# The up and down projections reordered so that token groups share weights, with the gated product as one GpSimd instruction

**Trace summary.** The page is one execution under the profiler, slowest core; times in us unless marked ns, Lnnn a source line. Parts: engine busy times, 40 slices in busy tenths (PEclk is TensorE's granted clock), DMA queues, the critical chain, the costliest instruction groups (busy, mean ns, idle before and its releaser), DMA issues.

```text
span 4305.1 us, 65040 instructions; the slowest of 8 cores (4288.1 to 4305.1 us)
## 1 busy us (share of the span) xinstructions
PE 3390.0 (79%) x21614; PEld 2107.0 (49%) x21685; DVE 2735.4 (64%) x4016; ACT 1483.2 (34%) x2520; POOL 1691.7 (39%) x2096
## 2 busy tenths in 40 slices
PE   3689998749997788779566989677888877798973
PEld 1355655426664555446333546444555544465542
DVE  4474545434427426542666797789788869969777
ACT  2245555432232123213332342334343434434231
POOL 0011102212246335434755453456354546636344
PEclk9899999869999899889888999899999999999997
DMA  9731221056777688776545766667766666676763
GB/s 180 110 64 42 46 45 39 27 113 118 133 146 178 113 164 169 136 137 124 133 88 98 115 101 116 122 121 145 128 106 108 104 132 134 142 119 100 113 130 82
DMA packets 189798, 486.64 MB, mean 113 GB/s; under 512 B 18968, under 2 KB 84760, under 8 KB 188440
## 3 DMA queue, kind: packets, MB, share of 16 engines
q0 software_dynamic: 90432, 325.66, 45.6%
q1 hardware_dynamic: 99040, 156.84, 14.5%
HBM read 742.59 MB, written 65.45 MB: 188 GB/s over the span
## 4 chain that ended last, share of the span: by engine, by line
PE 40%; DVE 18%; issue 13%; DMA 12%; POOL 10%; ACT 6%; DVEq 0%; POOLq 0%; SPq 0%; ACTq 0%
PE ps L574 19%; PE ps L386 6%; PE ps L653 5%; DMA h2S<-h2c 5%; POOL act L1641 4%; PE ps L606 4%; PE ps L393 2%; DVE cv L1331 2%; DVE cg L1322 2%; DVE up L1303 2%; DMA xt<-x 2%; DVE sums L1276 2%; PE ps L519 2%; ACT cg L893 2%; DMA src<-w_down 1%
## 5 line engine op out<-in xcount | busy, mean ns | idle before, releaser
L574 PE MATMUL ps<-bp,src 128*128 128x344 bf16 x5760 | 1002.3, 325 | 311.3 <-ACT cp L839 310.9
L574 PEld LDWEIGHTS ps<-bp,src 128*128 128x128 bf16 x5760 | 573.8, 102 | 684.5 <-issue 384.1
L574 PE MATMUL ps<-bp,sums 128*128 128x344 bf16 x4320 | 712.8, 316 | 46.6 <-DVE up L1303 40.1
L839 ACT ACTIVATE cp<-ps 128x344 f32<-128x344 f32 x756 | 333.5, 452 | 1189.4 <-PE ps L574 538.8
L1276 DVE TENSOR_TENSOR sums<-src 128x1024 bf16<-128x1024 bf16 (+1 forms) x504 | 599.8, 1190 | 37.7 <-DMA src<-w_down 21.2
L574 PEld LDWEIGHTS ps<-bp,sums 128*128 128x128 bf16 x4320 | 429.0, 100 | 285.6 <-issue 64.1
L574 PE MATMUL ps<-act,src 128*128 128x344 bf16 x2112 | 363.2, 322 | 96.4 <-ACT cp L839 92.6
L386 PE MATMUL ps<-hT,slabA 128*128 128x344 bf16 x2304 | 402.3, 318 | 18.6 <-ACT ub L741 12.6
L1189 DVE TENSOR_TENSOR T<-ps,cq 128x512 f32<-128x512 f32 (+4 forms) x360 | 216.3, 605 | 228.6 <-PE ps L448 154.2
L803 ACT ACTIVATE PT<-T,negc 128x512 bf16<-128x512 f32 (+4 forms) x360 | 234.4, 654 | 290.3 <-DVE T L1189 130.4
L1303 DVE TENSOR_TENSOR up<-ps,cp 128x344 f32<-128x344 f32 x396 | 197.0, 509 | 206.4 <-PE ps L574 105.8
(11 more groups left out here) (130 smaller groups left out, 4950.8 us busy)
## 6 DMA issues: line engine op xcount, KB each, us to landing
src<-w_up POOLq DMA_DIRECT2D x132, 768.0 KB, 8.1
src<-w_g POOLq DMA_DIRECT2D x48, 768.0 KB, 9.6
src<-w_down POOLq DMA_DIRECT2D x48, 768.0 KB, 7.3
src<-w_up POOLq DMA_DIRECT2D x132, 256.0 KB, 5.8
slabP<-w_ap POOLq DMA_DIRECT2D x48, 512.0 KB, 7.9
slabP<-w_out POOLq DMA_DIRECT2D x48, 512.0 KB, 5.8
xt<-x SPq DMA_DIRECT2D x6, 2752.0 KB, 27.3
xc<-x SPq DMA_DIRECT2D x48, 344.0 KB, 5.5
```

The costliest lines, as they stand in the source:

```text
L574: ins = e.matmul(bank(bk)[:, 0:TN], lhsT=wt[:, k * 128:(k + 1) * 128], rhs=rhs, start=(k == 0 and which in (1, 5, 2)), stop=(k == n - 1), ...
L839: e.activation(out=cp[m - 1][:], in_=bank(i % 2)[:, 0:TN], func=AF.Copy).then_inc(act_done, T.mark(act_done, (f"copy {m}", i)))
```

**Old kernel.**

| | before |
|---|---|
| lowest time of two runs | 4302.36 us |
| profiled execution, its time | 4307.03 us |
| its span | 4305.1 us |
| cores, spans | 4288.1 to 4305.1 us |
| granted TensorE clock, mean | 0.920 to 0.924 |
| PE / DVE / ACT / POOL busy | 79% / 64% / 34% / 39% |
| PE matmuls | 21614, 3390.0 us |
| DVE instructions | 4016, 2735.4 us |
| DMA | 486.64 MB, mean 113 GB/s |

**Reference program.**

```python
D_MODEL, D_FF = 2048, 5632
def causal_dwconv(a, conv_w, conv_b):
    L = a.shape[1]
    ap = jnp.pad(a, ((0, 0), (2, 0), (0, 0)))
    out = conv_b
    for j in range(3):
        out = out + ap[:, j:j + L] * conv_w[j]
    return out

def conv_ffn(h, w_up, conv_w, conv_b, w_down):
    a = causal_dwconv(h @ w_up, conv_w, conv_b)
    gate, val = jnp.split(a, 2, axis=-1)
    return (jax.nn.gelu(gate, approximate=True) * val) @ w_down
...
r = r + rmsnorm(mixer_block(rmsnorm(r, g1), ...), g1_post)
r = r + rmsnorm(conv_ffn(rmsnorm(r, g2), ...), g2_post)
```

**Patch.** Up weights are loaded and summed once for a set of units with the same channels: the first 11 for groups 0 and 1 together, then those 11 for group 2, then the other 33 for all three groups. All U units come first; then the D units, in two parts of 11 pairs for each group, with no flush between U and D. The operand of U stays on chip in four pieces per group, and VectorE makes the other three on chip. The activations are written to DRAM and read back for D. The down weights are cast once from DRAM to DRAM beside the U units; ScalarE issues their loads. The second tap of the value's convolution moves from ScalarE and GpSimd to VectorE. The product of gate and value is one GpSimd instruction for both token tiles; so is the halo copy.

```diff
-PARTS = ((0, 8), (8, 8), (16, 6))
+PART = 11
+EARLY = 11
 
 
 def all_units():
@@ -139,13 +140,13 @@
             steps.append(("unit", len(units)))
             units.append(("G", g, c, 0))
         steps += [("flush", len(units) - 1), ("wout", g)]
+    order = [(g, j) for j in range(EARLY) for g in range(2)] + [(2, j) for j in range(EARLY)]
+    order += [(g, j) for j in range(EARLY, NJ) for g in range(3)]
+    for g, j in order:
+        steps.append(("unit", len(units)))
+        units.append(("U", g, j, 0))
...
     for g in range(3):
-        for part, js in enumerate((range(0, 18), range(18, 34), range(34, 44))):
-            for j in js:
-                steps.append(("unit", len(units)))
-                units.append(("U", g, j, 0))
-            if part == 2:
-                steps.append(("flush", len(units) - 1))
+        for part in range(2):
             for op in range(8):
...
+def weight_sets():
+
+    of, members = [], []
+    for i, (k, g, a, b) in enumerate(UNITS):
+        same = k == "U" and i > U0 and UNITS[i - 1][2] == a
+        if not same:
+            members.append([])
+        members[-1].append(i)
+        of.append(len(members) - 1)
+    return of, members
...
+def sums_beside(i):
+
+    nxt = SET[i] + 1
+    if nxt >= NSET:
+        return nxt, (), (), ()
+    m, pos = len(MEMBERS[SET[i]]), i - MEMBERS[SET[i]][0]
+    if nxt == SD0:
+        return nxt, (), (), (1, 3, 2, 4) if pos == m - 1 else ()
+    if m == 1:
+        return nxt, (1, 3), (2, 4), ()
+    if m == 2:
+        return (nxt,) + (((1, 3), (), ()), ((2,), (4,), ()))[pos]
+    return (nxt,) + (((1,), (3,), ()), ((2,), (), ()), ((4,), (), ()))[pos]
...
-        first = INDEX["U", g + 1, 0, 0]
-        POST[first + 1] = (("C", g), "mean 1")
-        for c in range(16):
-            POST[first + 2 + c] = (("C", g), ("out", c))
+        first = INDEX["D", g + 1, 0, 0]
+        for n_, chunk in enumerate((range(0, 4), range(4, 6), range(6, 8), range(8, 10), range(10, 12), range(12, 14),
+                                    range(14, 16))):
+            POST[first + 1 + n_] = (("C", g), ("out" if n_ else "mean", chunk))
...
+        def load_down(i):
+
+            w = SET[i]
+            d = w - SD0
+            if d == 0:
+                p.wait_ge(pe_done, ("P", D0 - 2, 3))
+                p.wait_ge(got_wd, 15)
+            else:
+                p.wait_ge(pe_done, ("P", i - 3 if d >= 3 else D0 - 1, 4))
+                if d >= 3:
+                    p.wait_ge(dve_done, ("sum", w - 3, 4))
+            k, g, a, b = UNITS[i]
+            r = (a * 8 + b) * 128
+            e.dma_start(out=dsrc[d % 3][:], in_=wdS[r:r + 128, :]).then_inc(got_dsrc[d % 3],
+                                                                           T.mark(got_dsrc[d % 3], w, 16))
...
+        def d_pieces(f, vs):
+
+            p.wait_ge(got_act[f % 2], f)
+            for v in vs:
+                if f:
+                    if v != 5:
+                        p.wait_ge(pe_done, ("P", phase_unit(f - 1, 7), {3: 5, 4: 6, 6: 4}[v]))
+                else:
+                    p.wait_ge(pe_done, ("P", D0 - 3 if v == 3 else D0 - 2, 3))
+                before = {3: None, 5: 3, 4: 3, 6: 4}[v]
+                if before is not None:
+                    p.wait_ge(dve_done, ("d piece", f, before))
+                for r, k0, k1 in ((ra[f % 2], 0, 8), (rb[f % 2], 8, PART)):
+                    x = [r[:, :, u, :] for u in range(4)]
+                    dst, a, b = {3: (da[3][:, k0:k1, :], x[3], x[0]), 5: (x[3], x[2], x[3]),
+                                 4: (da[4][:, k0:k1, :], x[2], da[3][:, k0:k1, :]),
+                                 6: (da[6][:, k0:k1, :], x[1], da[4][:, k0:k1, :])}[v]
+                    ins = e.tensor_tensor(out=dst, in0=a, in1=b, op=ALU.subtract)
+                ins.then_inc(dve_done, T.mark(dve_done, ("d piece", f, v)))
...
         def conv_value(i):
             jv = NJ + UNITS[i][2]
-            p.wait_ge(pool_done, ("add v", i))
-            e.scalar_tensor_tensor(out=cv[:], in0=up[i % 2][1][:, 0:TW], scalar=cvec[:, C_CW0 + jv:C_CW0 + jv + 1],
-                                   in1=cv[:], op0=ALU.mult, op1=ALU.add).then_inc(
-                dve_done, T.mark(dve_done, ("conv v", i)))
-
-        def act_pieces(i):
-
-            if i is None or UNITS[i][2] % 2 == 0:
-                return
-            g, j = UNITS[i][1:3]
-            A = act[pair_slot(g, j // 2)]
-            p.wait_ge(pool_done, ("act", g, j, 1))
-            for v, x0, x1, before in ((5, 2, 3, None), (3, 3, 0, None), (4, 2, 3, 3), (6, 1, 4, 4)):
-                if before is not None:
-                    p.wait_ge(dve_done, ("act", g, j - 1, before))
-                e.tensor_tensor(out=A[:, v, :], in0=A[:, x0, :], in1=A[:, x1, :], op=ALU.subtract).then_inc(
-                    dve_done, T.mark(dve_done, ("act", g, j - 1, v)))
+            u, c = up[i % 2], cv[i % 2][:].rearrange("p t n -> p (t n)")
+            p.wait_ge(act_done, ("tap 2v", i))
+            e.scalar_tensor_tensor(out=c, in0=u[:, 1, 1:1 + TW], scalar=cvec[:, C_CW1 + jv:C_CW1 + jv + 1], in1=c,
+                                   op0=ALU.mult, op1=ALU.add).then_inc(dve_done, T.mark(dve_done, ("tap 1v", i)))
+            p.wait_ge(dve_done, ("tap 1v", i))
+            e.scalar_tensor_tensor(out=c, in0=u[:, 1, 0:TW], scalar=cvec[:, C_CW0 + jv:C_CW0 + jv + 1], in1=c,
+                                   op0=ALU.mult, op1=ALU.add).then_inc(dve_done, T.mark(dve_done, ("conv v", i)))
...
-        def add_value(i):
-            p.wait_ge(act_done, ("tap 1v", i))
-            e.tensor_tensor(out=cv[:], in0=cv[:], in1=tv[:], op=ALU.add).then_inc(
-                pool_done, T.mark(pool_done, ("add v", i)))
...
+        def activated(i):
 
             g, j = UNITS[i][1:3]
-            A = act[pair_slot(g, j // 2)]
-            b = before_pair(g, j // 2)
-            if b is not None:
-                p.wait_ge(pe_done, ("P", INDEX["D", b[0], b[1], 7], 3))
             p.wait_ge(act_done, ("gelu", i))
             p.wait_ge(dve_done, ("conv v", i))
-            for t, v in enumerate(((0, 3), (1, 2))[j % 2]):
-                ts = slice(t * TN, (t + 1) * TN)
-                e.tensor_tensor(out=A[:, v, :], in0=cg[j % 2][:, ts], in1=cv[:, ts], op=ALU.mult).then_inc(
-                    pool_done, T.mark(pool_done, ("act", g, j, t)))
+            if j % 2 == 0 and j:
+                p.wait_ge(put_act[g], (g, j // 2 - 1))
+            elif j == 0 and g == 2:
+                p.wait_ge(put_r1, 2)
+                p.wait_ge(dve_done, ("h2", 2, 7))
+            dst = staging[g][:, 1:3, :] if j % 2 else staging[g][:, 0:4:3, :]
+            e.tensor_tensor(out=dst, in0=cg[i % 2][:], in1=cv[i % 2][:], op=ALU.mult).then_inc(
+                pool_done, T.mark(pool_done, ("act", i)))
+
+        def halo(i):
+
+            g, j = UNITS[i][1:3]
+            if i >= U0 + 2:
+                p.wait_ge(dve_done, ("conv g", i - 2))
+                p.wait_ge(dve_done, ("conv v", i - 2))
+            else:
+                p.wait_ge(pe_done, ("mix", 2, 15, 1))
+            if g == 0:
+                ins = e.memset(up[i % 2][:, :, 0:2], 0.0)
+            elif follows(i):
+                p.wait_ge(dve_done, ("c22", i - 1))
+                p.wait_ge(dve_done, ("c12", i - 1))
+                ins = e.tensor_copy(out=up[i % 2][:, :, 0:2], in_=up[(i - 1) % 2][:, :, TW:TW + 2])
+            else:
+                p.wait_ge(pool_done, ("kept", INDEX["U", 1, j, 0]))
+                ins = e.tensor_copy(out=up[i % 2][:, :, 0:2], in_=carry[:, :, j, :])
+            ins.then_inc(pool_done, T.mark(pool_done, ("halo", i)))
...
+                w = SET[i]
+                new = i == MEMBERS[w][0] and i >= 1 and k != "D"
+                if new:
+                    load_src(w + 2, 0)
+                if k == "U" and i - 1 >= U0 and keeps(i - 1):
+                    kept(i - 1)
                 if k == "U":
-                    carried(i)
-                if i >= 1:
-                    load_src(i + 2, 1)
+                    halo(i)
+                if new:
+                    load_src(w + 2, 1)
+                if older(i) is not None:
+                    activated(older(i))
+                if k == "U" and (i - U0) % 2 == 0 and 0 <= (i - U0) // 2 - 2 < 16:
+                    cast_down((i - U0) // 2 - 2)
...
+        def load_act(f):
+            g, part = divmod(f, 2)
+            p.wait_ge(put_act[g], (g, 21 if part else 10))
+            if f == 0:
+                p.wait_ge(pe_done, ("P", D0 - 3, 3))
+            elif f == 1:
+                p.wait_ge(put_act[0], (0, 21))
+            else:
+                p.wait_ge(pe_done, ("P", phase_unit(f - 2, 7), 3))
+            o = (g * 22 + part * PART) * 4 * TN
+            load(got_act[f % 2], (f, "most"), ra[f % 2][:].rearrange("p k v n -> p (k v n)"), actS[:, o:o + 32 * TN])
```

(134 more changed lines are left out.)

481 lines of the change are left out of this document (232 added, 249 removed).

**After the run.** The edit saved 10.2% of the run time.

| | before | changed |
|---|---|---|
| profiled execution | 4307.03 us | 3871.09 us |
| lowest time | 4302.36 us | 3868.08 us |
| ratio to before, with 95% interval | 1 | 0.8982 [0.8927, 0.9036] |

Times and ratios here leave out executions in which one half of the chip had a lower clock; for the run with extra sums this leaves four cores, and for the run with the old h2 path one execution. The changed kernel took 3868.1 to 3905.0 us in seven executions.

The account below looks back on a forecast made before the run. TensorE, unfed behind ScalarE's copy and a nearly full VectorE, was taken as the bound: 204 x 9.45 = 1,930 us plus 60 makes 1,990 for 2,230; with some 30 us of side work, 4,305 becomes 4,035 us, between 3,910 and 4,150.

Parts of the forecast that it names:

- TensorE waits for a copy on ScalarE that waits for VectorE, which is nearly full: Up and down projections: 275 us of TensorE idle is for ScalarE's copy, held by in-order VectorE, 78 to 83% busy.
- GpSimd would lose an addition: Up units: the change takes an addition of 1.69 us per unit from GpSimd.
- VectorE at 7 or 8 us per unit: Up units: VectorE's work per unit should fall to 7 or 8 us, below TensorE's 8.33 us.
- An up unit will take 9.3 to 9.6 us: Both projections: units should run at 9.3 to 9.6 us, so 204 x 9.45 = 1,930 us.
- the densest stretch of before: Up and down projections before the change: the densest stretch does 56 matmuls in 9.6 us.
- 60 us more for the slow start, boundaries and DRAM: Both projections: 60 us for slow start, boundaries and activations' way through DRAM, added to 1,930 us, giving 1,990 us.
- Some 30 us gained on the residual's side work: Side work on the residual: some 30 us gained, part of the 270 us forecast to go.
- The down units: Down projection: 72 sets of 56 matmuls at 9.45 us, 680 us, among the 204 sets of both projections.
- The strongest way to slower: GpSimd's queue: product 2 us late in 132 units, 48 down units waiting 2 us per load; about 4,400 us; slower 0.05.
- The sum: Whole kernel: projections from 2,230 to 1,990 us, some 30 us on the residual's side work; 4,305 to about 4,035 us.
- 3.8 us as the mean: VectorE's four sums per set of weights: two of 1.20 us, one of 0.71, one of 0.68, so 3.8 us.

**Why the prediction was right on the direction and too small in size.**

**The main cause.** Of the 436 us, 310 us come from the up units, and two parts of the change are needed for that: VectorE makes the four sums of a set of weights once for two or three token groups, and the convolved value has two buffers and needs no addition on GpSimd. With both put back the kernel took 4172.5 us in place of 3868.1 us, and its up units 1,580 us in place of 1,269, so without them all of this gain is gone. With the sharing alone put back it took 4002.1 us, with the value's chain alone 3998.7 us. The even stretch from 2,458 to 2,563 us of before, ten units of 10.5 us, shows what both acted on (busy time by engine, then waits: us, times, longest):

```profile
2458.00:2563.00 105.00, 85.38 (x560) 52.79 (x559) 95.22 (x121) 48.94 (x80) 63.78 (x90) 1.00 0.64 100
```

```profile
ACT cp L839 <- DVE up L1303: 20.7, 15, 1.5
PE ps L574 <- ACT cp L839: 17.1, 20, 1.2
ACT cv L883 <- POOL act L1641: 14.8, 10, 1.5
```

VectorE was at 91%. Beside it ran a circle from product to product, of which these are the main links (start us, length us, what):

```profile
2484.59 1.79 POOL act L1641 x2
...
2488.94 0.45 ACT cp L839
...
2491.80 0.94 DVE cv L1331
...
2493.31 0.10 POOL up L1618
...
2493.91 0.49 POOL src L1475
2494.51 1.79 POOL act L1641 x2
```

The product is followed by ScalarE's taps, the copy behind them in the same queue, VectorE's result and taps, the halo copy, a weight load that GpSimd issues, and the next product, 9.92 us later. The sums of weights are not in this circle: none of the 133 pieces of the chain from 2,479 to 2,521 us is one. The product after that came 11.12 us later, since in every second unit VectorE also makes four subtractions of activations ahead of a result:

```profile
L1345 DVE TENSOR_TENSOR act<-act 128x344 bf16<-128x344 bf16 x17 | 11.6, 702 | 0.9
```

These 11.6 us in 84 (1.4 us per unit) went to the down stage with the change. They, the joined product, the joined halo copy and the new order of the units stayed changed in all runs, so what they are worth is not shown. The kernel with both parts put back runs its up units in 1,580 us, as before, but with VectorE at 66%; there the halo copy waits for a result that stands behind sums of weights. So the equal times do not show that the rest is worth nothing.

**"TensorE waits for a copy on ScalarE that waits for VectorE, which is nearly full": half right.** VectorE was at 91% there and its sums count: extra sums alone, with no extra load, brought a unit from 8.17 to 8.9 us with VectorE at 97%, and extra loads alone left the pace at 8.2 us. But the copy also waited behind the value's taps, which waited for GpSimd's product in the one buffer. The forecast counted that GpSimd would lose an addition and gave it no price, and it did not name the second buffer. With buffer, addition and the old order of ScalarE's taps put back, and VectorE only 58% busy, this circle cost 130 us. The forecast also put VectorE at 7 or 8 us per unit, where it came to 6.3: it left out that the subtractions of activations move away.

**"An up unit will take 9.3 to 9.6 us": the step that failed.** It took the densest stretch of before, 9.6 us for 56 matmuls, as nearly the best to be had. Once VectorE needs only 612 us of 794 and no tap waits for a product, TensorE runs without a gap at 8.17 us per unit and at the full clock of 2.4 GHz. For 99 units that is 809 us where 9.45 each gives 936: 127 us of the 166 that were missing. The Trainium skill (TensorE: Matmul & The Clock Gate, Back-to-back issue gap) gives N / 2.4 + 2.5 ns as the gap of an isolated matmul of N columns on the warm clock, so for 56 of them with 344 columns an estimated 8.17 us; the trace agrees. The same section has a stream of weight loads and matmuls go faster than that at many columns, about 131 ns for 512; here, with a weight load for each matmul, one of 344 columns took 146 ns (794 us for 5,439), and the measurement decides.

**"60 us more for the slow start, boundaries and DRAM": too small.** The first 33 up units took 460 us, 88 us over the forecast 312 and the 60 together. TensorE was busy for 318 of the 460 us. A matmul took 171 ns of this (1,862 of them) at a mean clock of 0.84, where the units with three groups took 146 ns at 1.00, so the lower clock makes an estimated 46 us; the other 142 us TensorE was idle. From 2,239 to 2,372 us of the changed kernel the units of the third group alone each need a set of weights, and GpSimd also casts the down weights from DRAM to DRAM. DMA packets and issues in this stretch (KB each, us to landing), and what was waited for:

```profile
DMA packets 3574, 18.14 MB, mean 136 GB/s; under 512 B 424, under 2 KB 424, under 8 KB 3251
...
src<-w_up POOLq DMA_DIRECT2D x10, 768.0 KB, 15.9
wdS<-w_down POOLq DMA_DIRECT2D x5, 1408.0 KB, 19.3
```

```profile
PE ps L644 <- ACT cp L910: 39.4, 6, 9.8
DVE sums L1384 <- DMA src<-w_up: 34.8, 5, 9.2
```

A load takes 15.9 us to land where 8.1 is the median of the whole kernel, and the 16 DMA engines are at 0.98. That the casts are what makes it so was not tried alone. What speaks for it is the kernel that loads a set for each unit: from 2,600 to 3,000 us, with no casts beside them, its loads landed in 8.6 us (the median).

**"Some 30 us gained on the residual's side work": too small.** From the first h2 piece to the first up result 608 us became 529. Before, VectorE wrote each h2 piece (of the normalized input of the up units) into one buffer, GpSimd made three more from it, and both stores had to land first; VectorE waited 93.4 us for them. With two buffers and one store it waits 18.1 us. With the old way put back the kernel took 3940.4 us, 70 us more, some 46 us of it ahead of the up units and about 30 within the first 33. The 33 us that are left between 46 and 79 were not traced to a cause.

**The down units: the pace was right, the count was not.** The forecast took 72 sets of 56 matmuls at 9.45 us, 680 us, and they took 619 us. But 24 of the 72 down units of before have six pairs of blocks and 42 matmuls. Both traces have 3,696 matmuls in this part, which is 66 sets, so the two projections hold 198 sets and not 204. At 9.45 us the 66 sets make 624 us; measured are 9.4 us per set, and 10.1 before (667 us). So 57 of the 61 us are the count. No run took apart what the 48 larger units, a third partial sum less and no flush gave.

**The strongest way to slower did not come.** It had the joined product too late in GpSimd's queue. GpSimd is idle for three quarters of the changed kernel's even stretch (210 of 794 us busy), and value and gate have two buffers each. With one buffer for the value and the addition back, the next tap waited for the product, 43 times and 63 us in 400, so the danger was real; in the changed kernel the tap has no such wait.

**The sum.** Forecast for the two projections 1,990 us, measured 1,888: 127 less in the units with three groups and 61 less in the down units, 88 more in the first 33. Ahead of them 49 us more were gained, and before they took 2,246 us (1,579 and 667) where the forecast read 2,230. So 4,035 becomes 3,869. The start was forecast 88 us too short, which hid a part of the 127 us.

**What to carry to other kernels.**

Where all engines wait a little in each step, look for the circle through the single buffer and the queues that work in order: an instruction that waits for a buffer holds up what stands behind it, here the copy that TensorE needs. Two such links can each look like a small part (130 us each) and make 304 us together, so they are best undone one by one and then both at once. Compare the traces too: two kernels can have the same time per unit with VectorE at 91% and at 66%. The price of a stretch that gets rid of its waits is TensorE's own time of it (8.17 us), not the densest stretch so far. Count the matmuls of the units before a time is multiplied by their number. That background transfers belong outside a stretch that already fills the DMA engines is likely from the loads of 15.9 us, and not shown by a run of its own.

**What was not expected of the hardware.**

The same subtraction on VectorE, 1,024 columns of bf16, takes 0.68 us or 2.5 us, by what GpSimd does beside it. Timeline of before, one unit:

```profile
2493.24 0.68 DVE L1276 TENSOR_TENSOR src<-src 128x1024 bf16<-128x1024 bf16 x1
...
2494.27 2.58 DVE L1276 TENSOR_TENSOR sums<-src 128x1024 bf16<-128x1024 bf16 x1
...
2494.51 1.78 POOL L1641 TENSOR_TENSOR act<-cg,cv 128x344 bf16<-128x344 f32 x2
```

and of the changed kernel:

```profile
2714.15 0.69 DVE L1384 TENSOR_TENSOR sums<-src 128x1024 bf16<-128x1024 bf16 x1
...
2715.18 2.45 DVE L1384 TENSOR_TENSOR src<-src 128x1024 bf16<-128x1024 bf16 x1
...
2715.41 1.66 POOL L1769 TENSOR_TENSOR st<-cg,cv 128x688 bf16<-128x688 f32 x1
```

The slow one begins just before GpSimd's product and ends after it, in both. Before, it happens once in each unit of the even stretch (three sums of 0.68 us and one of 2.58 us, 4.6 us per set, where the forecast took 3.8 us as the mean), now once in each set of three: the 31 instructions shown above with 2,372 ns on average, beside 94 of 684 ns. The Trainium skill (SBUF — State Buffer, Who interferes with whom) says that a VectorE instruction with two inputs in SBUF contends with a GpSimd instruction that reads SBUF, and that the order of issue decides which of them is blocked. The trace agrees in that one waits for the other. By the starts in the trace the order is the other way round: VectorE's instruction starts 0.24 us ahead and is the one that ends late, while the product takes its usual 1.66 us. In the kernel that sums a set for each unit, sums that start 0.47 us or more ahead of the product keep their 0.69 us. Starts and ends on GpSimd are rough in the trace.

With all loads of weights repeated, the DMA engines were at 0.89 of their time, the loads that the sums need landed in 8.9 us (the median), and the pace of the units was still 8.2 us. So here a share near full was no sign of a limit as long as the loads landed in time.
